# One scan of a decoder block on eight cores: GpSimd's products moved behind VectorE's masks, exponent rows made once per pair, and the scan entered on its data

## The chip, the cores and the metric

One Trainium2 chip, eight cores in two dies of four. Each core runs the same program on half of one of four sequences. The metric is the device time of the slowest core in microseconds, as the median of several runs. Engines are called by the names of the profile: PE is TensorE (PEld its weight loads), DVE is VectorE, ACT is ScalarE, POOL is GpSimd, SP is SyncE. An engine's name with a q behind it (POOLq) is that engine's queue.

## The reference, cut to what matters

Branch B of the layer is a state-space mixer. Its chunked scan is what the change touches:

```python
q, k, v, z, xbc, dt_raw, g_a, g_s = jnp.split(rmsnorm(h) @ w_in, offsets, axis=-1)
xs, bm, cm = jnp.split(silu(causal_depthwise_conv(xbc, conv_w, conv_b)), ...)
# in chunks of 128 tokens, 4 groups of 8 heads, a_cs = cumsum(dt * a_neg) in the chunk
y_diag = einsum('bcgels,bcsgep->bclgep', cb[:, :, :, None] * decay, xd)   # decay = exp(a_cs[l] - a_cs[s])
y_off  = einsum('bclgn,bcgepn,bcgel->bclgep', cc, prev_state, exp(a_cs))
y = y_diag + y_off + d_skip * xh
y = rmsnorm(y * silu(z), g_ssd)          # then @ w_ssd_br, gate, merge with the attention branch
```

A core has 1024 tokens (8 chunks) and all 32 heads (4 groups), so the scan is 32 steps, numbered n, with group g = n // 8 and chunk c = n % 8.

## The kernel before

The program has four stages. The first (to about 633 us in the profile) does the norm, the q, k, v projections, the sliding attention and the convolution of 44 blocks of channels, all interleaved by a list of ticks; a tick of the convolution is one projection of 512 tokens on PE. ACT writes the first tap, DVE adds three more in `taps` (L1367, both tensor inputs in SBUF), ACT takes a tanh (L1066) and DVE closes the block in `silu` (L1387). POOL copies three columns of halo (L1772, L1776) and issues every weight load (L1687). Barrier 1 (`barrier` and `all_ended`, L528) then holds every engine until all four have drained their queues.

The second stage is the scan. In step n the engines do, each in this order:

- PE: `z_tokens(n)` (L743, 16 products of 128x512, the z projection of one chunk), `x_tokens(n + 1)` (L719 to L721, turns), `decays(n + 1)` (L730, two products that give the exponents), `new_state(n)` (L753, not in the last chunk of a group), `y_off(n)` (L760), `y_diag(n)` (L771, L772, L775), and `v_turned(n - 2)` (L783).
- ACT: `state_bf16(n)` (L1116), `v_copy(n - 3)` (L1121), `z_tanh(n)` (L1125), `decay_exp(n + 1)` (L1131, L1137), `v_square(n - 1)` (L1141).
- DVE: `state_add(n - 1)` (L1442), `y_whole(n - 1)` (L1448, L1452), `masked(n)` (L1459, two mask products of 128x512 bf16 with both inputs in SBUF), `z_silu(n)` (L1465, one input in PSUM), `by_token(n + 1)` (L1475 to L1477, from PSUM).
- POOL: `state_decay(n)` (L1798), `gated(n - 1)` (L1808 y times z, L1811 times the gain; all in SBUF), `row_heads(n + 2)` (L1784, the rows of exponents for a step), now and then `skip_diagonal` (L1790, two products for a group) and two weight loads.

PSUM has eight banks. In the scan z has one bank (pb[3]), so `z_tokens(n)` waits until `z_silu(n - 1)` has read it; `v_turned` has pb[7]. Step 0 of the z projection runs before the barrier's wait on PE; the other steps' do not. `row_heads` runs 32 times, once per step, though its value depends only on the pair of groups (g // 2) and the chunk; it writes a ring of four tiles `Rq`. The order on each engine is written by hand; a wait is on a semaphore that counts. The step's engines meet here:

```python
e.wait_ge(s_D_act, db.freed(("D", n, q)))      # masked, DVE
...
e.wait_ge(s_mt, 2 * n + i // 2 + 1)            # y_diag, PE: first, then second mask product of the step
```

The third stage merges the branches (L577 on PE), the fourth is the feed-forward part, the last gate and the final norm; both are nearly all PE work.

## Time and profile before

| | us |
|---|---|
| median of 3 runs | 2429.5 (2425.78 to 2439.33) |
| span of the profiled execution, slowest core (core 1) | 2421.4 |
| median less this span (what lies around it, and the scatter of the runs) | 8.1 |
| spans of the eight cores | 2413.1 to 2421.4 |
| first stage's last projection ends, PE | about 633 |
| scan on PE, first z product of step 0 to the merge's first product | 633.5 to 829.8 |

The times of the runs are of whole executions; the profile is one more execution, of which the first to the last instruction of the slowest core is the span. The profiled execution has no time of its own beside that span, so a change is worked out on the span and carried to the median by the difference of 8.1 us. In timeline rows the columns are start, duration, engine, line, operation, shapes, count, and in brackets the idle time ahead with what ended it. A row with a count holds several instructions whose pipelined ends overlap.

### The profile page before, as it was taken

To read this page: it belongs to the slowest core of one execution; us is meant where nothing else is said; L and a number is where in the kernel's file an instruction comes from. 1 tells how busy PE (TensorE), PEld (TensorE's weight loads), DVE (VectorE), ACT (ScalarE), POOL (GpSimd) and SP (SyncE) were. 2 spreads that over 40 slices of the span, in tenths; PEclk is the share of its full clock that TensorE was granted. 3 is DMA by queue.
4 is the path that set the end of the run, shared out by engine and by line. 5 is a ranking of instruction groups with operands and counts; after the bars stand their busy time and mean duration, and the time that the engine had idled before them with its cause. 6 is when DMAs were issued, how large, how long until landed. Compare 5 with 4: busy or idle time off the path is not lost.

```text
span 2421.4 us, 33856 instructions; the slowest of 8 cores (2413.1 to 2421.4 us)
## 1 busy us (share of the span) xinstructions
PE 2288.4 (95%) x12050; PEld 1092.2 (45%) x12050; DVE 1095.8 (45%) x1659; ACT 638.5 (26%) x1074; POOL 636.9 (26%) x681
## 2 busy tenths in 40 slices
PE   5979999989899999999999999999999999999995
PEld 3435445544455544444444444444444444444442
DVE  4684778777799611211133342321322312315546
ACT  3324555566577601010111100000000000002332
POOL 0450000000288611111123212022021021124665
PEclk8989999999899999999999999999999999999997
DMA  9334304322222343444375274334344344363503
GB/s 242 122 72 70 58 16 88 69 44 53 55 41 41 57 92 62 79 78 87 70 184 112 44 127 82 70 71 86 70 80 77 70 75 82 70 121 54 88 18 122
DMA packets 34180, 193.72 MB, mean 80 GB/s; under 512 B 4064, under 2 KB 6496, under 8 KB 15072
## 3 DMA queue, kind: packets, MB, share of 16 engines
q0 software_dynamic: 23360, 154.94, 35.1%
q1 hardware_dynamic: 10656, 36.61, 4.6%
q8 instruction: 101, 1.65, 0.3%
q14 instruction: 63, 0.52, 0.1%
HBM read 336.89 MB, written 8.39 MB: 143 GB/s over the span
## 4 chain that ended last, share of the span: by engine, by line
PE 84%; DVE 8%; issue 3%; ACT 3%; POOL 1%; DMA 0%; DVEq 0%; SPq 0%; ACTq 0%; POOLq 0%
PE pb L577 49%; PE pb L939 12%; PE pb L585 11%; PE pb L743 3%; DVE arena L1344 2%; PE pb L632 1%; DVE arena L1620 1%; DVE arena L1459 1%; PE pair L672 1%; DVE arena L1367 1%; ACT arena L1075 1%; PE pair L670 1%; PE pb L623 1%; DMA arena<-xq 0%; DVE arena L1475 0%
## 5 line engine op out<-in xcount | busy, mean ns | idle before, releaser
L577 PE MATMUL pb<-arena 128*128 128x512 bf16 x5632 | 1224.6, 379 | 7.9 <-ACT arena L1292 4.2
L577 PEld LDWEIGHTS pb<-arena 128*128 128x128 bf16 x5632 | 551.0, 98 | 675.7 <-issue 14.9
L585 PE MATMUL pb<-arena 128*128 128x512 bf16 (+1 forms) x1760 | 404.8, 385 | 19.5 <-DVE arena L1344 13.3
L939 PE MATMUL pb<-arena 128*128 128x512 bf16 x1408 | 305.2, 379 | 7.9 <-DVE arena L1652 6.7
L585 PEld LDWEIGHTS pb<-arena 128*128 128x128 bf16 x1760 | 168.7, 100 | 219.4 <-issue 43.9
L1277 ACT ACTIVATE arena<-pb 128x512 f32<-128x512 f32 x88 | 52.2, 597 | 785.5 <-DVE pb L1631 785.4
L1612 DVE TENSOR_TENSOR arena<-pb,arena 128x512 f32<-128x512 f32 x224 | 154.8, 691 | 225.4 <-PE pb L939 152.1
L939 PEld LDWEIGHTS pb<-arena 128*128 128x128 bf16 x1408 | 137.2, 98 | 176.0 <-issue 11.7
L1631 DVE TENSOR_TENSOR pb<-pb,arena 128x512 f32<-128x512 f32 x120 | 83.7, 699 | 265.6 <-PE pb L577 265.3
L1367 DVE SCALAR_TENSOR_TENSOR arena<-arena 128x1024 f32<-128x1024 f32 x132 | 169.5, 1284 | 27.9 <-ACT arena L1059 18.0
L1876 POOL TENSOR_TENSOR arena<-arena 128x512 f32<-128x512 f32 x88 | 111.2, 1264 | 234.7 <-ACT arena L1277 234.7
L1652 DVE TENSOR_TENSOR arena<-pb,arena 128x512 bf16<-128x512 f32 x88 | 60.9, 692 | 245.3 <-PE pb L577 241.5
L1859 POOL TENSOR_TENSOR arena<-arena 128x512 f32<-128x512 f32 x90 | 114.6, 1273 | 81.6 <-ACT arena L1257 80.5
L1241 ACT ACTIVATE arena<-pb 128x512 f32<-128x512 f32 x64 | 38.2, 597 | 327.3 <-PE pb L577 327.3
L743 PE MATMUL pb<-arena 128*128 128x512 bf16 x512 | 116.9, 382 | 0.5 <-issue 0.5
L1257 ACT ACTIVATE arena<-arena 128x512 f32<-128x512 f32 x96 | 60.3, 628 | 164.7 <-DVE arena L1612 162.1
L1603 DVE TENSOR_TENSOR arena<-pb,arena 128x512 f32<-128x512 f32 x32 | 22.1, 692 | 179.8 <-PE pb L577 179.8
L1687 POOL DMA_DIRECT2D arena<-w_in x52 | 28.6, 551 | 258.0 <-PE pb L585 133.7
L1053 ACT ACTIVATE arena<-pb 128x512 f32<-128x512 f32 x88 | 52.8, 600 | 150.4 <-PE pb L585 150.4
L1596 DVE TENSOR_TENSOR arena<-pb,arena 128x512 f32<-128x512 f32 x32 | 22.1, 692 | 133.5 <-PE pb L577 133.5
L743 PEld LDWEIGHTS pb<-arena 128*128 128x128 bf16 x512 | 48.6, 98 | 55.1 <-issue 2.6
L1687 POOL DMA_DIRECT2D arena<-w_up x22 | 11.7, 532 | 227.4 <-PE pb L939 119.0
(205 smaller groups left out, 2079.3 us busy)
## 6 DMA issues: line engine op xcount, KB each, us to landing
arena<-w_in POOLq DMA_DIRECT2D x52, 1024.0 KB, 9.3
arena<-w_gate POOLq DMA_DIRECT2D x22, 1024.0 KB, 8.5
arena<-w_up POOLq DMA_DIRECT2D x22, 1024.0 KB, 8.6
arena<-w_down POOLq DMA_DIRECT2D x20, 1024.0 KB, 7.6
arena<-xq SPq DMA_DIRECT2D x4, 2048.0 KB, 15.9
arena<-xpq SPq DMA_DIRECT2D x4, 2048.0 KB, 10.8
arena<-w_ssd_br POOLq DMA_DIRECT2D x8, 1024.0 KB, 8.5
arena<-w_o POOLq DMA_DIRECT2D x8, 1024.0 KB, 12.8
```

The costliest lines, as they stand in the source:

```text
L577: ins = e.matmul(out=bk[:, 0:MW], lhsT=wb[:, k, cb * 128:(cb + 1) * 128], rhs=src[:, k, tg * MW:(tg + 1) * MW], start=(k == 0), stop=(k == ...
L585: ins = e.matmul(out=bk[:, 0:b - a], lhsT=wb[:, k, cb * 128:(cb + 1) * 128], rhs=src[:, k, a:b], start=(k == 0), stop=(k == KC - 1))
L743: ins = e.matmul(out=bk, lhsT=UT[:, k, cs], rhs=w[:, k], start=(k == 0), stop=(k == KC - 1))
L939: ins = e.matmul(out=bk[:, 0:MW], lhsT=wdn[cp][0][:, k, cb * 128:(cb + 1) * 128], rhs=ACTT[:, ring + k, tg * MW:(tg + 1) * MW], start=(k = ...
L1053: e.activation(out=pre[n % NB][:, 3 + tg * MW:3 + (tg + 1) * MW], in_=pacc.bank(key)[:, 0:MW], func=AF.Copy).then_inc(s_pacc_act, 1)
L1257: e.activation(out=sq[i % 2], in_=H[:, m, tg * MW:(tg + 1) * MW], func=AF.Square, scale=D ** -0.5).then_inc(s_hq, 1)
L1367: ins = e.scalar_tensor_tensor(out=cacc[s], in0=pre[s][:, j:j + TK], scalar=C("convw", blk * 4 + j, blk * 4 + j + 1), in1=cacc[s], op0=ALU ...
L1612: e.tensor_tensor(out=hv, in0=acc.bank(key)[:, 0:MW], in1=hv, op=ALU.add).then_inc(s_acc_dve, 1)
L1631: e.tensor_tensor(out=bk, in0=bk, in1=rsH[:, tg, :], op=ALU.mult).then_inc(s_gn, 1)
L1652: e.tensor_tensor(out=ACTT[:, ring + pp * 2 + cb, tg * MW:(tg + 1) * MW], in0=acc.bank(key)[:, 0:MW], in1=sgf[cb][tg], op=ALU.mult).then_i ...
L1859: e.tensor_tensor(out=ssum[:, tg, :], in0=ssum[:, tg, :], in1=sq[i % 2], op=ALU.add).then_inc(s_hs, 1)
L1876: e.tensor_tensor(out=sgf[cb][tg], in0=sgf[cb][tg], in1=rsH[:, tg, :], op=ALU.mult).then_inc(s_sr, 1)
```

## The change

Four edits, all in and around the scan:

1. `gated(n - 1)` on POOL is issued only after both mask products of step n are done (`s_mt` at 2n + 2).
2. The rows of exponents are made once per pair of groups and chunk, 16 times in place of 32, in eight tiles. The first four are made in the first stage at ticks 72 to 75 of the convolution, the next four in steps 0 to 3, and the second pair's eight in steps 8 to 15.
3. The scan is entered on its data: ACT and DVE no longer wait at barrier 1, PE waits for the last releases of the banks and for the blocks that step 0 reads, and `skip_diagonal(0)` moves on POOL from behind the barrier to in front of its drain. POOL and SP still wait for all four engines. Tiles move so that what is written early lies where only attention had data.
4. The z product of step 1 goes to pb[7] and runs in front of the loop, behind `decays(0)`; the loop's z products begin with step 2.

```diff
@@ -298,17 +300,18 @@
         A.lo = P0
         Sd = A.lo_alloc([128, 512], F32)
         grow = [A.lo_alloc([128, 512], F32) for _ in range(2)]
-        eD = [A.lo_alloc([128, 4, 128], BF16) for _ in range(2)]
         MT = [A.lo_alloc([128, 4, 128], BF16) for _ in range(2)]
         vg = [A.lo_alloc([128, 512], BF16) for _ in range(2)]
-        NR = 4
-        Rq = [A.lo_alloc([128, 4, 128], BF16) for _ in range(NR)]
+        Rq = [dtv_w[:, k * NT * 32:(k + 1) * NT * 32].bitcast(BF16).rearrange("p (h l) -> p h l", h=4) for k in (1, 3, 4, 7)]
+        Rq += [A.lo_alloc([128, 4, 128], BF16) for _ in range(NT - 4)]
         xd = [A.lo_alloc([128, 512], BF16) for _ in range(2)]
         xw = [A.lo_alloc([128, 512], BF16) for _ in range(2)]
-        zt = A.lo_alloc([128, 512], F32)
         yt = [A.lo_alloc([128, 512], F32) for _ in range(2)]
         zz = [A.lo_alloc([128, 512], F32) for _ in range(2)]
         vv = [A.lo_alloc([128, 512], F32) for _ in range(2)]
+        assert A.lo >= ATT0
+        zt = A.lo_alloc([128, 512], F32)
+        eD = [A.lo_alloc([128, 4, 128], BF16) for _ in range(2)]
         assert A.lo <= P1, (A.lo, P1)
         A.lo = P0
         dr = A.lo_alloc([128, NT, 128], F32)
@@ -461,6 +464,10 @@
         rsb = Banks(pb[6:7], s_rss, {"act": s_rss_act})
         acc = Banks(pb[0:4], s_acc, {"act": s_acc_act, "dve": s_acc_dve})
         aux = Banks(pb[4:7], s_aux, {"act": s_aux_act, "dve": s_aux_dve})
+        def z_bank(n):
+
+            return pb[7] if n == 1 else zb.bank(("z", n))
+
         PLAN = []
         CH = {}
         LAST = []
@@ -510,6 +517,7 @@
         AT_TICK = {t + 6: n // 4 for t, n in SC_TICK.items() if n % 4 == 3}
         LR_TICK = {DTM + 6 + 3 * i: i for i in range(4)}
+        RQ_TICK = {DTM + 18 + c: c for c in range(4)}
         NS = 4 * NT
         NCH = FF // 128
         FGROUPS = [(0, NCH % 8)] if NCH % 8 else []
@@ -723,11 +731,11 @@
                 def decays(n):
                     g, c = n // NT, n % NT
-                    e.wait_ge(s_R, n + 1)
+                    e.wait_ge(s_R, g // 2 * NT + c + 1)
                     for q in range(2):
                         j = 32 * ((2 * g + q) % 4)
                         bk = claim(db, ("D", n, q), "act")
-                        e.matmul(out=bk[:, 0:512], lhsT=expL[j:j + 24, g // 2, c, :], rhs=Rq[n % NR][j:j + 24].rearrange("p h l -> p (h l)"), start=True, stop=True).then_inc(s_D, 1)
+                        e.matmul(out=bk[:, 0:512], lhsT=expL[j:j + 24, g // 2, c, :], rhs=Rq[c][j:j + 24].rearrange("p h l -> p (h l)"), start=True, stop=True).then_inc(s_D, 1)
                 zw = {}
@@ -738,7 +746,12 @@
                         zw[g] = [chunk(("z", 2 * g + i), "w_in", 0, KC, OFF_Z + g * 512 + i * 256, OFF_Z + g * 512 + (i + 1) * 256)[1] for i in range(2)]
                         assert zw[g][0] % 2 == 0
                     w = wpair[zw[g][0] % NW // 2].rearrange("p (t k c) -> p k t c", t=2, k=KC)
-                    bk = claim(zb, ("z", n), "dve").rearrange("p (t c) -> p t c", t=2)
+                    if n == 1:
+                        zb.claim(("z", n), "dve")
+                        bk = z_bank(n)
+                    else:
+                        bk = claim(zb, ("z", n), "dve")
+                    bk = bk.rearrange("p (t c) -> p t c", t=2)
                     for k in range(KC):
                         ins = e.matmul(out=bk, lhsT=UT[:, k, cs], rhs=w[:, k], start=(k == 0), stop=(k == KC - 1))
                     ins.then_inc(s_z, 1)
@@ -778,6 +791,8 @@
                 def v_turned(n):
                     e.wait_ge(s_vg, n + 1)
+                    if n == 0:
+                        e.wait_ge(s_z_dve, zb.freed(("z", 1)))
                     bk = claim(vtb, ("vt", n), "act").bitcast(BF16)
                     for i in range(4):
                         ins = e.transpose(out=bk[:, i * 128:(i + 1) * 128], in_=vg[n % 2][:, i * 128:(i + 1) * 128], identity=identb)
@@ -855,11 +870,18 @@
                 e.drain().then_inc(s_end["pe"], 1)
                 e.wait_ge(s_st_dve, stb.given["dve"])
                 z_tokens(0)
-                all_ended(e, 1)
+                e.wait_ge(s_pacc_act, pacc.given["act"])
+                e.wait_ge(s_pacc_dve, pacc.given["dve"])
+                e.wait_ge(s_silu, 1 + max(q for q in range(NPB, NCB) if CONVB[q][1] in (0, 1, 2, 3, 16, 20)))
                 x_tokens(0)
                 decays(0)
+                e.wait_ge(s_paux_act, paux.given["act"])
+                e.wait_ge(s_paux_dve, paux.given["dve"])
+                z_tokens(1)
+                e.wait_ge(s_pair_act, prb.given["act"])
+                e.wait_ge(s_silu, NCB)
                 for n in range(NS):
-                    if n >= 1:
+                    if n >= 2:
                         z_tokens(n)
                     if n + 1 < NS:
                         x_tokens(n + 1)
@@ -1206,8 +1228,8 @@
                         e.wait_ge(s_st_dve, g + 1)
                         e.activation(out=Sbf[:, g, :], in_=S32[:, g, :], func=AF.Copy).then_inc(s_sb, 1)
                 tanh_half(NCB - 1)
-                barrier(e, "act", 1)
-
+                e.drain().then_inc(s_end["act"], 1)
+                e.wait_ge(s_paux, paux.filled(("at", NT - 1)))
                 z_tanh(0)
                 decay_exp(0)
                 for n in range(NS):
@@ -1565,7 +1587,9 @@
                         if a >= 1:
                             silu(a - 1)
                 silu(NCB - 1)
-                barrier(e, "dve", 1)
+                e.drain().then_inc(s_end["dve"], 1)
+                e.wait_ge(s_paux, paux.filled(("at", NT - 1)))
+                e.wait_ge(s_dt2, 10)
                 z_silu(0)
                 by_token(0)
                 for n in range(NS + 1):
@@ -1712,6 +1736,12 @@
                     e.wait_ge(s_paux_dve, paux.freed(("rot", r)))
                     e.tensor_tensor(out=dst, in0=r1[:, 0:ncols], in1=r2[:, 0:ncols], op=ALU.add).then_inc(s_rope, 1)
+                def row_heads(p, c):
+
+                    if p:
+                        e.wait_ge(s_D, db.filled(("D", NT + c, 1)))
+                    e.tensor_tensor(out=Rq[c], in0=bc(expR[:, p, c, :].unsqueeze(1), [128, 4, 128]), in1=bc(quadb.unsqueeze(2), [128, 4, 128]), op=ALU.mult).then_inc(s_R, 1)
+
                 def rows_of_a(i):
                     hf, c0 = i // 2, i % 2 * 4
@@ -1757,6 +1787,12 @@
                     open_rope = (what, a, b) if what in ("q", "k", "kp") else None
                     if t + 1 in LR_TICK:
                         rows_of_a(LR_TICK[t + 1])
+                    if t in RQ_TICK:
+                        e.wait_ge(s_lr, 4)
+                        e.wait_ge(s_paux, paux.filled(("lr", 3)))
+                        e.wait_ge(s_dt1, 4 + 4)
+                        e.wait_ge(s_dt2, 4 + 6)
+                        row_heads(0, RQ_TICK[t])
                     if what == "x":
                         tag, blk = CONVB[a]
                         if b == 0:
@@ -1775,13 +1811,6 @@
                             e.wait_ge(s_pacc_act, pacc.freed(("x", a, b)))
                             e.tensor_copy(out=halo[:, blk, 0:3], in_=pre[a % NB][:, TK:TK + 3]).then_inc(s_halo, 1)
                 early_weights(NTK)
-                barrier(e, "pool", 1)
-
-                def row_heads(n):
-                    g, c = n // NT, n % NT
-                    if n >= NR:
-                        e.wait_ge(s_D, db.filled(("D", n - NR, 1)))
-                    e.tensor_tensor(out=Rq[n % NR], in0=bc(expR[:, g // 2, c, :].unsqueeze(1), [128, 4, 128]), in1=bc(quadb.unsqueeze(2), [128, 4, 128]), op=ALU.mult).then_inc(s_R, 1)
                 def skip_diagonal(g):
                     if g >= 2:
@@ -1810,16 +1839,20 @@
                     e.wait_ge(s_v, n + 1)
                     e.tensor_tensor(out=vg[s], in0=vv[s], in1=grow[g % 2], op=ALU.mult).then_inc(s_vg, 1)
-                row_heads(0)
+                e.wait_ge(s_paux, paux.filled(("at", NT - 1)))
                 skip_diagonal(0)
-                row_heads(1)
+                barrier(e, "pool", 1)
                 for n in range(NS + 1):
                     if n < NS and n % NT < NT - 1:
                         state_decay(n)
+                    if n < NS:
+                        e.wait_ge(s_mt, 2 * n + 2)
                     if n >= 1:
                         gated(n - 1)
-                    if n + 2 < NS:
-                        row_heads(n + 2)
+                    if n < 4:
+                        row_heads(0, n + 4)
+                    elif NT <= n < 2 * NT:
+                        row_heads(1, n - NT)
                     if n < NS and n % NT == 5 and n // NT + 1 < 4:
                         skip_diagonal(n // NT + 1)
                     if n < NS and n % NT == 1 and n >= NT:
```

## Rows read from the trace of the kernel before

**Rows 1.** The page, profiled execution of core 1.
```profile
span 2421.4 us, 33856 instructions; the slowest of 8 cores (2413.1 to 2421.4 us)
```

**Rows 2.** Windows of the scan's entry and of its steady part; busy us by engine.
```profile
633.50:657.30 23.80, 15.11 (x92) 7.65 (x93) 16.46 (x23) 10.40 (x17) 11.49 (x11) 0.71 0.32 66
663.16:824.40 161.24, 156.81 (x1289) 87.16 (x1287) 147.75 (x278) 123.00 (x250) 139.07 (x122) 1.00 0.22 41
```

**Rows 3.** Timeline of PE: z products of steps 1, 2, 3, 23, 24, 30, 31.
```profile
650.77 4.83 PE L743 MATMUL pb<-arena 128*128 128x512 bf16 x16
...
657.30 3.62 PE L743 MATMUL pb<-arena 128*128 128x512 bf16 x16
...
663.16 3.61 PE L743 MATMUL pb<-arena 128*128 128x512 bf16 x16
...
778.85 3.61 PE L743 MATMUL pb<-arena 128*128 128x512 bf16 x16
...
784.18 3.62 PE L743 MATMUL pb<-arena 128*128 128x512 bf16 x16
...
818.84 3.62 PE L743 MATMUL pb<-arena 128*128 128x512 bf16 x16
...
824.39 3.62 PE L743 MATMUL pb<-arena 128*128 128x512 bf16 x16
```

**Rows 4.** The mask products' line: duration min/median/max in ns, and who waited.
```profile
L1459 DVE TENSOR_TENSOR arena<-arena x64: 417/419/2490, 647.3 to 827.9; 128x512 bf16<-128x512 bf16 x64
...
  PE pair L771: 4.4, 7
```

**Rows 5.** Timeline of DVE and POOL around a stretched pair of masks.
```profile
666.87 0.75 DVE L1459 TENSOR_TENSOR arena<-arena 128x512 bf16<-128x512 bf16 x2
...
671.83 2.32 DVE L1459 TENSOR_TENSOR arena<-arena 128x512 bf16<-128x512 bf16 x2
...
671.41 1.05 POOL L1798 TENSOR_TENSOR arena<-arena 128x512 f32<-128x512 f32 x1
672.41 1.45 POOL L1808 TENSOR_TENSOR arena<-arena 128x512 f32<-128x512 f32 x1
```

**Rows 6.** Groups of 657.3 to 824.4: ACT's z tanh and what it waits for.
```profile
L1125 ACT ACTIVATE arena<-pb 128x512 f32<-128x512 f32 x29 | 17.3, 597 | 16.9 <-PE pb L743 16.5
```

**Rows 7.** Timeline of the barrier and the entry, all engines.
```profile
633.59 0.53 POOL L1687 DMA_DIRECT2D arena<-w_in  x1 [8.10 <-PE pb L585]
...
635.17 4.06 DVE L1367 SCALAR_TENSOR_TENSOR arena<-arena 128x1024 f32<-128x1024 f32 x3 [2.40 <-ACT arena L1059]
...
640.57 1.23 DVE L1387 SCALAR_TENSOR_TENSOR arena<-arena 128x1024 bf16<-128x1024 f32 x1 [0.19 <-ACT arena L1066]
...
643.49 0.58 PE L719 MATMUL pb<-arena 128*128 128x128 bf16 x4 [6.37 <-POOLq L528]
...
644.19 0.69 DVE L1465 SCALAR_TENSOR_TENSOR arena<-arena,pb 128x512 f32<-128x512 f32 x1 [2.40 <-ACT arena L1125]
...
644.73 2.03 POOL L1790 TENSOR_TENSOR arena<-arena 128x512 bf16<-128x512 bf16 x2
...
646.13 0.28 DVE L1477 TENSOR_TENSOR arena<-pb,arena 128x128 bf16<-128x128 f32 x1
```

**Rows 8.** The queue instructions of the barriers' line, durations in ns.
```profile
L528 POOLq DRAIN  x2: 4479/7132/9785, 633.6 to 1207.0; - x2
L528 DVEq DRAIN  x2: 715/985/1255, 640.6 to 1221.0; - x2
```

**Rows 9.** Windows of the entry; the share before DMA's is PE's granted clock.
```profile
640.00:642.00 2.00, 0.00 (x0) 0.00 (x0) 1.60 (x2) 0.39 (x1) 0.00 (x0) 0.50 0.38 78
...
652.00:654.00 2.00, 2.00 (x8) 0.81 (x7) 1.88 (x3) 0.12 (x1) 1.52 (x2) 0.69 0.00 0
```

**Rows 10.** Timeline of the convolution where the first exponent rows would be made.
```profile
564.60 4.07 DVE L1367 SCALAR_TENSOR_TENSOR arena<-arena 128x1024 f32<-128x1024 f32 x3 [0.24 <-ACT arena L1059]
...
572.79 0.16 DVE L1410 TENSOR_TENSOR arena<-pb,arena 128x4 f32<-128x4 f32 x1 [1.31 <-PE pb L694]
```

More of the change, by code:

```diff
@@ L232, in build @@
         cacc = [A.lo_alloc([128, TK], F32) for _ in range(NB)]
+        ATT0 = A.lo
         attE = [A.lo_alloc([128, 4, 256], BF16) for _ in range(2)]
@@ L243, in build @@
         A.lo = P3
-        dtv_m = A.lo_alloc([128, 8, NT, 32], F32)
+        dtv_w = A.lo_alloc([128, 8 * NT * 32], F32)
+        dtv_m = dtv_w.rearrange("p (k t h) -> p k t h", k=8, t=NT)
         expL = A.lo_alloc([128, 2, NT, 128], BF16)
@@ L1124, in z_tanh @@
                     e.wait_ge(s_z, zb.filled(("z", n)))
-                    e.activation(out=zt, in_=zb.bank(("z", n))[:, 0:512], func=AF.Tanh, scale=0.5).then_inc(s_zt, 1)
+                    e.activation(out=zt, in_=z_bank(n)[:, 0:512], func=AF.Tanh, scale=0.5).then_inc(s_zt, 1)
                 def decay_exp(n):
@@ L1464, in z_silu @@
                         e.wait_ge(s_v, n - 1)
-                    e.scalar_tensor_tensor(out=zz[n % 2], in0=zt, scalar=1.0, in1=zb.bank(("z", n))[:, 0:512], op0=ALU.add, op1=ALU.mult).then_inc(s_z_dve, 1)
+                    e.scalar_tensor_tensor(out=zz[n % 2], in0=zt, scalar=1.0, in1=z_bank(n)[:, 0:512], op0=ALU.add, op1=ALU.mult).then_inc(s_z_dve, 1)
                 def by_token(n):
```

## The prediction

> **What bounds the kernel now.** I read the page first: a span of 2421.4 us on core 1 [rows 1]. The change works in the scan and just ahead of it, so I cut that stage in windows. From the z product of step 3 to that of step 31, PE is busy 156.8 of 161.2 us at the full clock, with DVE at 147.8 and POOL at 139.1 [rows 2]. The reader is to see there that PE has little air left, which caps what an edit on POOL can give. The entry, 633.5 to 657.3 us, is the opposite: PE is busy 15.1 of 23.8 us, at a mean clock of 0.71 [rows 2].
>
> Then the timeline of PE gives the pitch of a step [rows 3]. Where nothing holds it, a step takes 824.39 - 818.84 = 5.55 us, and 784.18 - 778.85 = 5.33 us where a group's last chunk (no `new_state`) leads into the next group. Between the starts of steps 3 and 31 lie 28 steps, 25 of the first kind and 3 of the second: 25 x 5.55 + 3 x 5.33 = 154.7 us. They took 161.2, so 6.5 us are stalls.
>
> The mask products' line says where they come from. A mask product takes 417 ns at best and up to 2490 ns, and PE's `y_diag` waited for one 7 times, 4.4 us in all [rows 4]; the other 2.1 us are shorter delays of the same steps. The timelines of DVE and POOL side by side show the cause. The pair at 666.87 took 0.75 us. The pair at 671.83 took 2.32 us, until 674.15, and beside it POOL ran its `state_decay` and then the first product of `gated`, which ended at 673.86 and itself took 1.45 us [rows 5]. Each of the two engines waits for the other's instruction.
>
> The barrier is the last view. DVE's last `silu` ends at 641.80, but PE goes on at 643.49 behind an idle time of 6.37 us that a queue instruction of POOL ended [rows 7]. That is POOL's drain: 9785 ns from 633.6, so until 643.4, while DVE's ends with its last instruction (1255 ns from 640.6) [rows 8]. POOL had sent a weight load at 633.59 [rows 7] and did nothing else; its drain holds everyone.
>
> **Edit 1, the gated products behind the masks.** POOL's two products move from beside the masks to behind them, where DVE does `z_silu` and `by_token`, which read PSUM. In a steady step, counted from the end E of PE's z product, DVE's masks lie at about E + 4.9 to 5.7 (0.6 tanh, 0.6 `z_silu`, 1.5 `by_token`, 0.6 `state_add`, 1.4 `y_whole`, with handoffs), and PE needs the first at E + 5.55 + 1.1 = E + 6.65, the 1.1 being the short products between z and `y_diag`. So unstretched masks leave 1.0 us of slack and the stall goes: gain up to 6.5. POOL behind the masks needs 2 x 1.3 for `gated`, so it is free at E + 8.4; `state_decay` may only start behind the next `state_add`, E + 9.2, and ends at 10.3, just ahead of the next masks at 10.4. In the steps where `skip_diagonal` (2.0 us, [rows 7]) or two weight loads follow as well, POOL is late and meets the masks. That is 6 steps; four of them stay within the slack of 1.0, and one or two (step 13 has exponent rows too) exceed it by up to 1. I leave 1.0 us for them: gain 5.5, bounds 0 (the stretch only moves) and 6.5.
>
> The Trainium skill ("SBUF — State Buffer", section "Who interferes with whom") says that a DVE instruction with two SBUF inputs contends with a GpSimd instruction that reads SBUF, and that the second to issue is blocked until the first ends. The trace agrees for the masks (419 against 2490 ns). By that rule `z_silu` and `by_token` are free of it, and the moved `skip_diagonal` of edit 3 is not: it would cost 1.0 us there, and nothing without the rule.
>
> **Edit 2, the exponent rows.** 32 x 1.04 us of POOL become 16, of which 4 lie in the convolution and 12 in the scan. POOL isn't the bound, so the 16 saved are worth nothing themselves; they make the room used above. The four in the convolution meet DVE's taps at 564.60, three products of two SBUF inputs. Nothing on POOL runs beside taps in this trace, so I bound it: 0 if they don't block each other, 4 x 1.04 = 4.2 if each delays DVE and DVE sets the pace. It doesn't: DVE waits 1.31 us for PE in each such block [rows 10], and the ticks spread the four over two blocks. I take 0, hidden behind that idle time; without that cover it would be 2 to 4 us.
>
> **Edit 3, entering on data.** DVE starts `z_silu(0)` behind its own `silu`, at 641.9 in place of 644.19 [rows 7]; ACT's last tanh of the stage ends by 640.4 (`silu` waited for it, [rows 7]), so the z tanh and the exponents of step 0 are ready in time. Against it stands the moved `skip_diagonal(0)`: after the weight load it would run from 634.1 to 636.2 and DVE's last taps begin at 635.17 [rows 7], on the path that ends in the last `silu`. If taps and POOL block each other as the masks do, that costs one POOL product, 1.0 us; the bounds are 0 and 1.0, and I take 1.0, since the operand pattern is that of the masks. Call the start of `z_silu(0)` T: 641.9 + 1.0 = 642.9. POOL still drains until 643.4; its first `state_decay` is then ready at 644.5 and is wanted at about T + 4.6 = 647.5, so that wait is hidden.
>
> **Edit 4, one z product ahead.** z of step 1 (4.83 us before, [rows 3]) moves into PE's hole behind z of step 0. From T on DVE sets the entry. `by_token(0)` ends at T + 2.2 (644.19 to 646.41 in rows 7), the masks of step 0 follow at once, and those of step 1 start one DVE cycle later, less the `z_silu` that lies between them otherwise: 671.83 - 666.87 = 4.96 [rows 5], less 0.6, so T + 6.6. PE then does `y_diag(1)` and can start the z product of step 2 at T + 8.3 = 651.2. Before, that product started at 657.30 [rows 3]. Gain of edits 3 and 4 so far: 6.1 us.
>
> From it goes the clock. PE idles from about 641.3 (633.5 + 3.6, some 0.7 for `x_tokens(0)` and `decays(0)`, and 3.5) to T + 2.2 = 645.1, then works in pieces. Before, idle since 637, it stood at 0.50 (1.2 GHz) at 640 to 642, and came back only inside 652 to 654, a window that PE filled [rows 9]; z of step 1 paid 4.83 - 3.62 = 1.2 us for that [rows 3]. Now z of step 2 stands in that place. Bounds: 0 if the clock holds, 3.6 if all of its 3.62 us run at half the clock. I take 1.2, the nearest row. Net of the entry: 6.1 - 1.2 = 4.9.
>
> **The sum.** 4.9 + 5.5 + 0 = 10.4 us, a span of 2411.0. The merge and all behind it are PE work that starts as soon as the scan ends, and their weights are loaded in the same order relative to it, so it arrives at the end. With the 8.1 us between this span and the median: 2429.5 - 10.4 = 2419.1, rounded 2419.
>
> **The rivals.**
> A. All costs stay away (no block by `skip_diagonal`, the clock holds, no leftover stall): 10.4 + 1.0 + 1.2 + 1.0 = 13.6, so 2415.9. For it: all three were taken from the nearest row, none is seen. Against: the idle time of 3.7 us on PE.
> B. The steady part gains nothing: `state_decay` and exponent rows, not `gated`, are what stretches the masks, or late POOL work meets each pair. Gain 4.9, so 2424.6. For it: in rows 5 the stretch begins under `state_decay`. Against: that one was late only because POOL was full.
> C. The entry's gain is lost: the clock stays low for the whole z product of step 2 (3.6) and the taps wait in the convolution as well (4.2). Gain 10.4 - 2.4 - 4.2 = 3.8, so 2425.7.
> D. Slower. The wait makes `v_square(n - 1)` late; it stands on ACT in front of `state_bf16(n + 1)` and `z_tanh(n + 1)`. ACT waits 16.5 us over 29 steps for PE's z product ahead of its tanh [rows 6], 0.57 us per step. `gated` now ends 2.7 us behind the masks and ACT needs 0.8 + 0.6 + 0.6 more before the tanh, which then is due about 0.6 to 0.7 us before z is. If vg came 1.7 us later than that in each step, the tanh would be 1.0 late; with the 1.0 of DVE's slack gone too, PE would be held. The kernel gets slower once these 28 steps take over 161.2 + 4.9 = 166.1 us, a mean pitch of 5.93; at 6.3 us it is 28 x 6.3 - 166.1 = 10.3 us slower, 2439.8.
> A change below 0.5% of the median, 12.1 us, is about what a measurement of this kernel can't tell from none; my forecast lies within it.
>
> **Chances.** Forecast case (gain 8 to 12.5) 0.50; A 0.22; B 0.11; C 0.10; D 0.07. A straddles the line of 12.1 us, and the forecast case reaches it with the scatter of a median, so faster 0.30, same 0.64, slower 0.06. The range leaves out D and the far end of A: 2412 to 2427, which takes in A to C with 1 to 3 us of scatter between medians of runs.
>
> **What the profile would show.** Masks all near 0.42 us but for a handful; `y_diag`'s waits for them near 0 instead of 4.4 us; 28 steps in 155 to 156.5 us. Two z products back to back from 633.5; `z_silu(0)` 1 to 2.3 us earlier; z of step 2 at 650 to 652 and longer than 3.6 us. One of the last taps 1 us longer than 1.28. POOL's drain still ends near 643.4 with nobody but POOL and SP behind it. Wrong if: masks still stretched (B), z of step 2 near 7 us (C), or ACT's tanh later than its z product with PE waiting for `z_silu` (D).

## The result, and the profile after

Over 20 runs each the medians are 2435.4 us before and 2428.8 us after. Runs in which a die was disturbed are left out of the comparison, and they are many here; without them the ratio is 0.9953 (95% interval 0.9931 to 0.9975). On the 2429.5 us shown before, that is 11.4 us less (6.1 to 16.8), or 2418.1 us; the forecast was 10.4 less, 2419.1. The interval excludes a change of zero, but at 0.47% the gain lies just within the 0.5% that counts as the same.

The page of the changed kernel, and two rows of its view by cores (span, mean granted clock):

```profile
span 2428.1 us, 33654 instructions; the slowest of 8 cores (2405.5 to 2428.1 us)
PE 2294.1 (94%) x11837; PEld 1099.1 (45%) x12050; DVE 1089.5 (45%) x1659; ACT 634.4 (26%) x1074; POOL 617.0 (25%) x665
core 0: 2428.1 us, clock 0.970
core 4: 2405.5 us, clock 0.985
```

Core 0 began the z product of step 0 some 19 us later than core 4; that arose ahead of everything the change touches. So I read core 4, and measure intervals inside the scan. The steady one agrees over all eight cores to 0.1 us, whether they start the scan early or late; the entry doesn't, and its ranges are given. "z0" is the start of the z product of step 0, and so on. The same two windows as in [rows 2]:

```profile
628.63:646.21 17.58, 13.45 (x93) 7.03 (x93) 14.83 (x23) 10.66 (x19) 6.17 (x7) 0.90 0.41 90
651.91:810.55 158.64, 156.95 (x1288) 86.46 (x1286) 141.43 (x278) 119.21 (x250) 117.78 (x104) 1.00 0.21 42
```

The entry, z0 to z2, went from 23.80 us (core 1) to 17.58 us; the medians over the cores are 23.98 and 17.84. The steady 28 steps went from 161.24 to 158.64. The window between, z2 to z3, is 5.70 us (651.91 - 646.21), after 663.16 - 657.30 = 5.86. The sum z0 to z31 is 181.9 us on core 4, and 190.9 on core 1 of the trace of before: 9.0 us. Core 4 against core 4 it is 8.7, and by the medians 8.9. The z products, beside [rows 3]:

```profile
628.63 3.61 PE L756 MATMUL pb<-arena 128*128 128x512 bf16 x16 [0.47 <-issue]
...
632.83 3.63 PE L756 MATMUL pb<-arena 128*128 128x512 bf16 x16
...
646.21 3.61 PE L756 MATMUL pb<-arena 128*128 128x512 bf16 x16
```

Two stand back to back at the front, and the third runs in 3.61 us, at full clock. The mask products' line and who waited for it, beside [rows 4]:

```profile
L1481 DVE TENSOR_TENSOR arena<-arena x64: 411/420/1261, 640.5 to 814.0; 128x512 bf16<-128x512 bf16 x64
...
  POOL arena L1837: 35.5, 28
...
  PE pair L784: 0.7, 1
```

The longest mask product fell from 2490 to 1261 ns, and PE's wait for one from 4.4 us in 7 places to 0.7 in one. But of the 28 pairs of the steady part 13 still take over 1 us, where 10 did before; they are shorter now (at most 2.32 us against 2.85). POOL's `gated` waits 35.5 us for the masks, as the edit says. It holds others in turn: ACT's `v_square` waited 28.5 us for `gated` in that part, 10.7 us before. What that costs is shown below. The timeline of the entry, beside [rows 7]:

```profile
628.71 0.53 POOL L1711 DMA_DIRECT2D arena<-w_in  x1 [8.09 <-PE pb L593]
629.25 2.04 POOL L1819 TENSOR_TENSOR arena<-arena 128x512 bf16<-128x512 bf16 x2
630.29 4.87 DVE L1389 SCALAR_TENSOR_TENSOR arena<-arena 128x1024 f32<-128x1024 f32 x3 [2.40 <-ACT arena L1081]
...
636.49 1.23 DVE L1409 SCALAR_TENSOR_TENSOR arena<-arena 128x1024 bf16<-128x1024 f32 x1 [0.19 <-ACT arena L1088]
...
638.07 0.69 DVE L1487 SCALAR_TENSOR_TENSOR arena<-arena,pb 128x512 f32<-128x512 f32 x1 [0.35 <-issue]
...
639.06 1.04 POOL L1827 TENSOR_TENSOR arena<-arena 128x512 f32<-128x512 f32 x1 [7.76 <-POOLq L536]
```

`z_silu(0)` (L1487) starts 9.44 us after z0; the forecast was 642.9 - 633.5 = 9.4. `skip_diagonal(0)` (L1819) runs beside the taps, which take 4.87 us in place of 4.06. POOL still sits behind its queue's drain (L536), and on this core comes out with time to spare:

```profile
L536 POOLq DRAIN  x2: 4479/7174/9869, 628.8 to 1193.2; - x2
```

`z_silu(0)` starts 9.4 us after z0 on all sixteen cores of two profiles of this kernel. z0 to z2 is 17.6 us on six of them. On six more it is 17.8 to 17.9, and on four 18.4. On these four the drain ended later (it took 11.4 us on core 1), `state_decay(0)` met the masks of step 0, and they took 1.61 us in place of 0.76.

### The profile page after: what moved, and what is told of

Same layout as the page of the kernel before. It is cut to its first block, busy times and chain, and to the rows that moved or that the text cites. A ratio compares the mean times of both kernels' runs of the same rounds, so it can differ in the third digit from the quotient of the medians.

```text
span 2428.1 us, 33654 instructions; the slowest of 8 cores (2405.5 to 2428.1 us)
## 1 busy us (share of the span) xinstructions
PE 2294.1 (94%) x11837; PEld 1099.1 (45%) x12050; DVE 1089.5 (45%) x1659; ACT 634.4 (26%) x1074; POOL 617.0 (25%) x665
## 4 chain that ended last, share of the span: by engine, by line
PE 83%; DVE 8%; issue 4%; ACT 3%; POOL 1%; DMA 0%; DVEq 0%; SPq 0%; ACTq 0%; POOLq 0%
PE pb L585 49%; PE pb L961 12%; PE pb L593 12%; PE pb L756 2%; DVE arena L1366 2%; PE pb L640 1%; DVE arena L1389 1%; DVE arena L1644 1%; PE pair L680 1%; PE pair L678 1%; PE pb L631 1%; ACT arena L1097 1%; DVE arena L1481 1%; DVE arena L1497 1%; DMA arena<-xq 0%
## 5 line engine op out<-in xcount | busy, mean ns | idle before, releaser
L585 PEld LDWEIGHTS pb<-arena 128*128 128x128 bf16 x5632 | 551.5, 98 | 676.6 <-issue 16.8
L1636 DVE TENSOR_TENSOR arena<-pb,arena 128x512 f32<-128x512 f32 x224 | 154.7, 691 | 225.4 <-PE pb L961 152.1
L1389 DVE SCALAR_TENSOR_TENSOR arena<-arena 128x1024 f32<-128x1024 f32 x132 | 172.2, 1304 | 27.6 <-ACT arena L1081 17.7
L1366 DVE SCALAR_TENSOR_TENSOR arena<-arena 128x256 bf16<-128x256 f32 x128 | 70.6, 622 | 0.8
## 6 DMA issues: line engine op xcount, KB each, us to landing
arena<-xpq SPq DMA_DIRECT2D x4, 2048.0 KB, 10.5
```

Source lines behind the costliest of these rows:

```text
L585: ins = e.matmul(out=bk[:, 0:MW], lhsT=wb[:, k, cb * 128:(cb + 1) * 128], rhs=src[:, k, tg * MW:(tg + 1) * MW], start=(k == 0), stop=(k == ...
L1366: ins = e.scalar_tensor_tensor(out=dst[:, k, q * 256:(q + 1) * 256], in0=xq[i % 3][:, k, :], scalar=C("gmix", k, k + 1), in1=rsq[i % 2], o ...
L1389: ins = e.scalar_tensor_tensor(out=cacc[s], in0=pre[s][:, j:j + TK], scalar=C("convw", blk * 4 + j, blk * 4 + j + 1), in1=cacc[s], op0=ALU ...
L1636: e.tensor_tensor(out=hv, in0=acc.bank(key)[:, 0:MW], in1=hv, op=ALU.add).then_inc(s_acc_dve, 1)
```

## The experiments

All are read by the same two intervals. Steps 3 to 31 without any stall would take 154.7 us. Where a kernel's cores differ, the range over all of them stands.

| kernel | z0 to z3, us | z3 to z31, us |
|---|---|---|
| before | 29.4 to 30.7 | 161.2 |
| after (two profiles) | 23.3 to 24.1 | 158.6 |
| before + edit 1 alone | 29.0 to 30.5 | 162.8 |
| before + rows once, in the scan | 29.4 to 30.6 | 159.4 (three cores 161.0) |
| after without edit 1 | 24.7 to 27.6 | 159.15 (two cores 160.6 to 160.9) |
| after, second pair's rows left out | 23.3 to 24.1 | 156.2 |
| after, barrier kept on ACT and DVE | 24.6 to 26.0 | 158.3 to 158.65 |
| after, z of step 1 back in the loop | 26.3 to 27.0 | 158.25 |
| after + three moves on POOL | 22.6 to 24.0 | 155.7 to 156.0 |
| the same without edit 1 | 24.8 to 27.2 | 154.75 |
| the same, edit 1 in steps 0 to 3 only | 22.5 to 24.2 | 155.0 to 156.0 |

**Edit 1 alone, in the kernel before.**

```diff
                         state_decay(n)
+                    if n < NS:
+                        e.wait_ge(s_mt, 2 * n + 2)
                     if n >= 1:
```

> The kernel before with edit 1 alone: the gated products wait for both mask products, all 32 sets of exponent rows stay in the scan, the barrier stays. Measured by the 28 steps from the start of the z product of step 3 to that of step 31: 161.2 us before, 158.6 after the whole change, 154.7 without a stall. Theory 1 (the gated products beside the masks made the stalls, and the exponent rows of each step only make POOL late for its state_decay): 158.5 to 160.5, since in the steps of the changed kernel that still have rows the pitch is 0.1 to 0.2 above 5.55. Theory 2 (what helped is the POOL work saved, not the wait): 161 or more. The entry, from the z product of step 0 to that of step 2, stays at 23.6 to 23.8.

Measured: 162.8 us, 1.6 worse than without it. My theory 1 failed here, and only theory 2's range holds. The masks' line of this kernel, and one step of it:

```profile
L1459 DVE TENSOR_TENSOR arena<-arena x64: 410/700/1259, 646.3 to 827.6; 128x512 bf16<-128x512 bf16 x64
...
  PE pair L771: 2.7, 6
```

```profile
697.39 1.03 POOL L1784 TENSOR_TENSOR arena<-arena 128x512 bf16<-128x512 bf16 x1
698.39 1.04 POOL L1798 TENSOR_TENSOR arena<-arena 128x512 f32<-128x512 f32 x1
...
699.05 0.99 DVE L1459 TENSOR_TENSOR arena<-arena 128x512 bf16<-128x512 bf16 x2
...
700.43 1.28 POOL L1808 TENSOR_TENSOR arena<-arena 128x512 f32<-128x512 f32 x1 [1.00 <-DVE arena L1459]
```

The median mask product is 700 ns here, against 419 in [rows 4]. The wait puts `gated` and the row of exponents late in the step, so `state_decay` runs straight behind the row and reaches into the masks. The long stretches are gone, and shorter ones take their place: 25 of the 28 pairs take over 1 us, where 10 did. Not all of the loss lies in the masks. In steps 7, 15 and 23, 0.8 us each is lost on the way over ACT that the next but one run shows.

**Rows once, without edit 1.** The kernel before with one row per pair and chunk, made inside the scan (the main lines; the eight tiles come with them).

```diff
-                    if n + 2 < NS:
-                        row_heads(n + 2)
+                    if n + 2 < NT:
+                        row_heads(0, n + 2)
+                    elif NT <= n < 2 * NT:
+                        row_heads(1, n - NT)
```

> The kernel before with the rows of exponents made once per pair and chunk, all inside the scan (steps 0 to 5 and 8 to 15), no wait added, the barrier kept. So far: 161.2 us for the 28 steps before, 162.8 with the wait alone, 159.15 (undisturbed cores) in the changed kernel without the wait. Theory 5 (the saved rows are the gain, since a full POOL is what puts state_decay and gated beside the masks): 159 to 159.6. Rival (the entry on data, which shifts the engines against each other, gives it): 161. Entry unchanged, 23.6 to 24.3.

Measured: 159.4 us on five cores, 1.8 less than before, and 161.0 to 161.1 on three. Step 10 took 7.6 to 7.8 us on all eight. It shows what is left without the wait:

```profile
697.70 1.04 POOL L1784 TENSOR_TENSOR arena<-arena 128x512 bf16<-128x512 bf16 x1
698.69 1.12 POOL L1688 DMA_DIRECT2D arena<-w_in  x2
699.82 1.06 POOL L1798 TENSOR_TENSOR arena<-arena 128x512 f32<-128x512 f32 x1
700.82 1.27 POOL L1808 TENSOR_TENSOR arena<-arena 128x512 f32<-128x512 f32 x1
```

```profile
694.45 0.75 DVE L1460 TENSOR_TENSOR arena<-arena 128x512 bf16<-128x512 bf16 x2
...
700.00 3.79 DVE L1460 TENSOR_TENSOR arena<-arena 128x512 bf16<-128x512 bf16 x2
```

```profile
704.54 5.30 PE L744 MATMUL pb<-arena 128*128 128x512 bf16 x16
```

A row and two weight loads make `state_decay` late. It starts at 699.82, ahead of the masks at 700.00, `gated` follows at once, and the pair takes 3.79 us instead of 0.75. The 161.0 of three cores is something else, and no sign for the rival. Behind the wait in step 10 the granted clock fell on them, and the z product of step 11 took 5.1 to 5.3 us (granted clock 0.68 over it on core 1) where the other five needed 3.61.

**After without edit 1.**

```diff
                         state_decay(n)
-                    if n < NS:
-                        e.wait_ge(s_mt, 2 * n + 2)
                     if n >= 1:
```

> The changed kernel without edit 1: gated is issued as soon as its inputs are there. Theory 1: the stalls come back where gated falls beside the masks, 28 steps in 160 to 161.5 us. Theory 2 (the saved exponent rows alone gave the gain): 158.6 or less. Entry unchanged at 17.6.

Measured: 159.15 us against 158.64 steady, between the ranges of the two theories, and 1.4 us or more lost at the entry, which was expected unchanged. (On two cores the clock fell behind step 10 as above: 160.6 and 160.9.) So with rows once in place the wait is worth 0.5 in the steady part. POOL and DVE at two places of this kernel:

```profile
644.05 1.83 DVE L1481 TENSOR_TENSOR arena<-arena 128x512 bf16<-128x512 bf16 x2
...
683.57 0.76 DVE L1481 TENSOR_TENSOR arena<-arena 128x512 bf16<-128x512 bf16 x2
```

```profile
644.34 1.26 POOL L1837 TENSOR_TENSOR arena<-arena 128x512 f32<-128x512 f32 x1 [0.48 <-DVE arena L1474]
...
683.98 1.47 POOL L1837 TENSOR_TENSOR arena<-arena 128x512 f32<-128x512 f32 x1 [0.83 <-DVE arena L1474]
```

Both engines are released by the same `y_whole` (L1474). In a steady step `gated` starts 0.41 us behind the masks; it is then POOL's product that waits (1.47 us in place of 1.26), and the masks take 0.76. At the entry it starts 0.29 us behind, gets in between the two masks, and they take 1.83. A `gated` with `state_decay` well ahead of it was never what stretched the masks in the steady part.

The 0.5 is a difference of two larger sums. By the pitches of the steps the wait saves 3.3 us in steps 6, 10, 16 and 22, where POOL is late, and costs 2.8 in others. Of the cost, 0.3, 0.8 and 0.6 us fall on steps 7, 15 and 23, the last chunk of a group, where the step is short (5.33 us, and the kernel without the wait keeps to it). In step 23 of the changed kernel the masks take 0.76 us, and it still comes 0.6 late:

```profile
767.12 1.28 POOL L1840 TENSOR_TENSOR arena<-arena 128x512 bf16<-128x512 f32 x1
768.49 0.63 ACT L1163 ACTIVATE arena<-arena 128x512 f32<-128x512 f32 x1 [1.88 <-POOL arena L1840]
...
770.87 0.69 DVE L1487 SCALAR_TENSOR_TENSOR arena<-arena,pb 128x512 f32<-128x512 f32 x1 [0.98 <-ACT arena L1147]
...
771.71 3.61 PE L756 MATMUL pb<-arena 128*128 128x512 bf16 x16 [0.32 <-DVE arena L1487]
```

The late second product of `gated` (L1840) holds `v_square` (L1163), behind which ACT's z tanh (L1147) is late, so `z_silu` (L1487), and at last PE's next z product.

**After, with the second pair's rows left out.** The rows of groups 2 and 3 are not made; the decays of those steps use the first pair's and no longer wait for others.

```diff
-                    elif NT <= n < 2 * NT:
-                        row_heads(1, n - NT)
```

> The changed kernel with the second pair's exponent rows left out of steps 8 to 15 (the scan's second half then uses the first pair's rows, so part of the computation is left out). Theory 3 (those rows make POOL late, so that state_decay and skip_diagonal meet the masks): the stalls of steps 8 to 16, 2.5 us, shrink to under 0.8, 28 steps in 156.3 to 157. Rival (the wait of gated itself leaves ScalarE or VectorE late): stalls stay, 158 or more.

```profile
652.79:808.99 156.20, 155.77 (x1288) 86.43 (x1286) 136.84 (x278) 120.21 (x250) 109.42 (x96) 1.00 0.24 42
```

Measured: 156.20 us, as theory 3 has it. The eight rows that remain in steps 8 to 15 cost 158.64 - 156.20 = 2.4 us. The steps' pitches in the changed kernel say the same: from z10 to z16 they are 5.77, 5.68, 5.69, 5.94, 6.42 and 6.10, together 2.5 us above 5.55 (5.33 for the last).

**After, with the barrier kept on ACT and DVE.**

```diff
-                e.drain().then_inc(s_end["dve"], 1)
-                e.wait_ge(s_paux, paux.filled(("at", NT - 1)))
+                barrier(e, "dve", 1)
```

(ACT in the same way.)

> The changed kernel with barrier 1 kept on ScalarE and VectorE, PE still free to run z of step 1 in its hole. Theory 4 (the barrier's end, POOL's drain, is about 1.3 us later than VectorE's own end in the changed kernel, and the z product ahead gave the rest): entry of 18.8 to 19.2 us against 17.6. Rival (the barrier held most of the gain): entry 21 or more.

Measured: z0 to z2 is 18.9 to 20.5 us (median 19.4), against 17.6 to 18.4 (median 17.8); three cores lie within the 18.8 to 19.2 that was expected. The z tanh waits for the barrier, and `z_silu(0)` with it:

```profile
643.75 0.69 DVE L1486 SCALAR_TENSOR_TENSOR arena<-arena,pb 128x512 f32<-128x512 f32 x1 [1.56 <-ACT arena L1147]
```

It starts 10.5 to 11.4 us after z0, as the length of POOL's drain varies over the cores (9.5 to 10.4 us), and not 9.4. Dropping that wait gives 1.3 us or more, 1.6 by the medians.

**After, with z of step 1 back in the loop.**

```diff
-                z_tokens(1)
...
-                    if n >= 2:
+                    if n >= 1:
```

> The changed kernel with the z product of step 1 back in the loop. VectorE starts the scan at the same time, but PE does this product after y_diag of step 0. From the start of z of step 0 to that of step 2 it took 17.6 us; one more step of PE work, or of VectorE where that is longer, comes on top: 17.6 + 3.5 (z at the full clock) to 17.6 + 5 = 21.1 to 22.6 if the product ahead was worth its PE time, with the clock low for longer. Rival (VectorE sets the entry and the product hides behind it): under 19.

Measured: z0 to z2 takes 20.7 to 21.5 us, 3.0 more than after by the medians. This is the largest piece at the entry. Over z0 to z31 it is 184.7 us against 182.1, 2.6 of the 8.9, and the kernel without edit 1 loses about as much there (185.1).

**Three moves on POOL**, which the runs above point to: `skip_diagonal(0)` ahead of the weight load, the second pair's rows in steps where POOL does little else, and the two products of a later `skip_diagonal` in two steps.

```diff
+        ROWS_2 = [8, 10, 12, 15, 16, 18, 19, 20]
...
-                early_weights(NTK)
...
                 skip_diagonal(0)
+                early_weights(NTK)
...
-                    elif NT <= n < 2 * NT:
-                        row_heads(1, n - NT)
-                    if n < NS and n % NT == 5 and n // NT + 1 < 4:
-                        skip_diagonal(n // NT + 1)
+                    elif n in ROWS_2:
+                        row_heads(1, ROWS_2.index(n))
+                    if n < NS and n % NT in (5, 6) and n // NT + 1 < 4:
+                        skip_diagonal(n // NT + 1, ((dgh, dhi),) if n % NT == 5 else ((dgl, dlo),))
```

> The changed kernel with three moves on POOL: skip_diagonal(0) ahead of the last weight load, where VectorE has 2.4 us of idle time behind its taps, and no longer beside the last taps (they took 4.87 in place of 4.06 us); the second pair's rows spread over steps 8, 10, 12, 15, 16, 18, 19, 20; each later skip_diagonal split over two steps. Theory 3 (POOL's backlog, where three or more extra instructions follow one another, is the rest of the stalls): 28 steps in 156 to 157 us against 158.65, entry 0.8 us less on the undisturbed cores, 16.8. Rival (any row beside gated costs 0.14 wherever it stands): 157.5 to 158.

```profile
622.30 4.65 DVE L1390 SCALAR_TENSOR_TENSOR arena<-arena 128x1024 f32<-128x1024 f32 x3 [0.73 <-ACT arena L1082]
...
636.86 0.69 DVE L1488 SCALAR_TENSOR_TENSOR arena<-arena,pb 128x512 f32<-128x512 f32 x1 [0.35 <-issue]
```

Measured: 155.7 to 156.0 us steady, 2.9 less than after. Of the 1.0 us left, 0.6 is step 23, late over ACT as before. At the entry the stretched taps are now those of a block earlier, and `z_silu(0)` comes 636.86 - 628.24 = 8.62 us after z0 in place of 9.44. The 16.8 us expected for z0 to z2 were not met: it is 16.9 to 17.9. And on five of eight cores the z product of step 2 then took 4.1 to 4.8 us in place of 3.61. It had come forward into the low clock (granted clock 0.76 over it on core 1). So little of the 0.8 us is left at z3, 22.6 to 24.0 against 23.3 to 24.1.

**The same, without edit 1.**

> The three moves and no wait of gated at all. If the wait earns its place only at the entry (in the changed kernel without it z of step 2 came 1.3 us or more later and step 2 took 5.9 to 7.4 us): from z of step 0 to that of step 3 24.7 to 27 us against 22.9 to 23.8 with the wait in steps 0 to 3, and 28 steps in 155 to 156. If the moves alone cure the entry too: 23 to 24.

```profile
652.12 6.20 PE L757 MATMUL pb<-arena 128*128 128x512 bf16 x16
...
660.25:815.00 154.75, 152.52 (x1274) 86.40 (x1286) 132.98 (x278) 123.80 (x250) 119.96 (x102) 1.00 0.26 43
```

Measured: 154.75 us, which is 25 steps of 5.55 and 3 of 5.33 with nothing left to stall. The wait is not needed in a steady step at all. At the entry it is: z0 to z3 rises by 2 to 3 us. Up to 2.6 us of that are the clock's. The stretched masks of step 1 leave PE waiting, and the z product of step 2 takes 4.5 to 6.2 us on seven of eight cores.

**The same, with edit 1 in steps 0 to 3 only.**

```diff
-                    if n < NS:
+                    if n < 4:
                         e.wait_ge(s_mt, 2 * n + 2)
```

> The same with the wait of gated only in steps 0 to 3. In the changed kernel without the wait the steps without rows ran at 5.55 us all the same, so if the wait is needed only at the entry, 28 steps take 155.5 to 157 us, no more than with it. Rival (the wait keeps masks free throughout): 157.5 or more.

Measured: z0 to z3 22.5 to 24.0 us and 155.0 to 156.0 steady. It was then timed beside the changed kernel on one chip, in 5 rounds.

> The three moves on POOL with the wait of gated only in steps 0 to 3, timed. Against the kernel before the profile's parts give: 28 steps 161.2 to 155.0 to 155.9 us, entry to step 3 from 29.4 to 30.7 down to 22.9 to 23.8; sum 12 to 13.5 us, 0.9945 to 0.9950. If the scan's gain does not reach the end of the kernel: 0.998 or more.

> The changed kernel itself, timed on the same chip: 9 us by the parts of its profile, 0.9955 to 0.997, that is 3 us (0.1%) above the kernel with the moves.

Against the kernel before, this version's ratio is 0.9943 (0.9923 to 0.9963), and that of the changed kernel 0.9959 (0.9940 to 0.9978). The intervals overlap, so timing alone doesn't settle that it is the better of the two. The intervals of the scan do: on core 4 z0 to z31 takes 23.03 + 155.63 = 178.7 us, against 181.9.

## Why the prediction was right or wrong

**The entry ahead of the clock's term: right.** Forecast from z0 to z2 6.1 us less, measured 23.58 to 17.58 on core 4, 6.0, and 6.1 by the medians. T was met to 0.1 us. The parts were taken away one by one. By the medians of z0 to z2, z ahead is worth 3.0, no barrier on ACT and DVE 1.6, the wait 1.2. The forecast gave nothing at the entry to the wait by name; it used unstretched masks in step 1 (T + 6.6), and these are the wait's doing.

**`skip_diagonal(0)` beside the taps: right.** Forecast 1.0, measured 4.87 - 4.06 = 0.8. Putting it ahead of the weight load took those 0.8 away again (8.62 after 9.44).

**The four rows in the convolution: nothing on the path, but for a reason that has two halves.** They do block DVE; the taps beside two of POOL's products took 5.99 us, against 4.07 in [rows 10] (a third product ended just as they began):

```profile
559.71 5.99 DVE L1389 SCALAR_TENSOR_TENSOR arena<-arena 128x1024 f32<-128x1024 f32 x3 [0.24 <-ACT arena L1081]
559.79 2.03 POOL L1743 TENSOR_TENSOR arena<-arena 128x512 bf16<-128x512 bf16 x2
```

From the weight load just ahead of that block to z0 there are 628.63 - 558.11 = 70.52 us, and 70.51 in the trace of before. So DVE's 1.9 us stay in its idle time, as forecast. The Trainium skill ("SBUF — State Buffer", section "Who interferes with whom") has a DVE instruction with two SBUF inputs contend with a GpSimd one that reads SBUF, the first to issue keeping the other out. The trace agrees for taps (4.07 against 5.99) and masks, and who comes first is seen in the 0.29 and 0.41 us above.

**The clock: a term that was mis-sized.** I took 1.2 us for a z product of step 2 at a low clock. The granted clock (the share ahead of the last two numbers) in windows of core 4:

```profile
636.50:640.40 3.90, 0.00 (x0) 0.00 (x1) 3.43 (x6) 2.56 (x5) 1.04 (x1) 1.00 0.08 29
640.40:641.00 0.60, 0.57 (x8) 0.44 (x8) 0.55 (x2) 0.00 (x0) 0.00 (x0) 1.00 0.67 242
641.00:642.00 1.00, 1.00 (x4) 0.28 (x3) 1.00 (x3) 0.66 (x2) 0.64 (x1) 0.58 0.76 250
644.00:644.50 0.50, 0.50 (x4) 0.10 (x2) 0.39 (x1) 0.50 (x2) 0.50 (x1) 0.50 0.00 0
644.50:645.00 0.50, 0.50 (x4) 0.11 (x2) 0.50 (x2) 0.34 (x2) 0.02 (x1) 0.94 0.00 0
```

On this core PE idles 3.9 us at the full 2.4 GHz. The clock falls to 1.2 GHz after PE has resumed with short products, and is back before the z product of step 2 at 646.21. On core 0 it fell while PE idled (at 657.5, where PE resumed at 659.18) and was back at 664.3, with z2 at 665.21. There DVE waited for slow exponents, and z2 came 17.83 us after z0 in place of 17.58. The z product of step 2 took 3.6 us on all sixteen cores, so the term of 1.2 measured 0 to 0.3. The step that failed was to put the new z product where the one that paid had stood [rows 3, 9].

That it didn't pay is a matter of about a microsecond, and partly luck: the clock was back only 0.7 to 2.5 us ahead of it. In the kernels whose step 2 falls a little otherwise it does pay, up to 1.1 us with the three moves, 1.7 to 1.9 on three cores of after without edit 1, and up to 2.6 with the moves and no wait. The mechanism of the forecast stands; its place and size did not hold for this kernel.

**The steady part: the step that failed.** "Unstretched masks leave 1.0 us of slack and the stall goes" was given to edit 1, for 5.5 us, and "the 16 saved are worth nothing themselves" to edit 2. Measured: both edits together give 2.6 us (161.24 to 158.64), and the 28 steps that were to take 155 to 156.5 us take 158.6. Edit 1 alone costs 1.6. Edit 2 alone gives 1.8, and the wait on top of it 0.5. (Edit 2 takes 20 rows out of the scan, and not 16: four of those left lie in the convolution.) What stretches the masks in the kernel before is a full POOL: `state_decay` comes late, just ahead of the masks or between them, and `gated` follows into them. In all ten stretched pairs of the 28 steps before, `state_decay` starts from 0.46 us ahead of the masks to 0.94 behind their start. In the other 18 steps it starts over 1 us ahead or isn't there, and no pair is stretched, though `gated` is not ordered in them either. In an uncrowded step `gated` loses the race by itself. I had the row for that in hand, 671.41 for `state_decay` against 671.83 for the masks [rows 5], gave it to rival B, and priced POOL's late steps at 1.0 us in all. They cost 3.9: 2.5 in steps 10 to 15, most of them with one of the second pair's rows, 0.2 in steps 4 and 5 behind the first pair's last rows, and 1.2 in steps 6, 7, 22 and 23, behind a `skip_diagonal` (steps 5 and 21). Of these 3.9, 1.7 are lost in steps 7, 15 and 23, over the way that rival D names: a late POOL makes `gated` late there by way of the wait. Moving these away took 2.9 us off, and without the wait as well all 3.9.

**The sum.** 6.0 at the entry, 0.15 between, 2.6 steady: 8.8, and 8.7 to 9.0 from the sums z0 to z31. Forecast 10.4 was the entry's 6.1, less 1.2 that didn't come, and 5.5 that was 2.6. Two misses of opposite sign, -2.9 and +1.2, leave 1.7 too much. That the forecast came so near the measured time is to that extent luck: the largest term of the sum, 5.5, was twice what came. The timed runs can't show it, since 10.4 and 8.8 us both lie within the interval of 6.1 to 16.8. What arrives at the end is what the scan gained: the eight cores have a median span of 2417.75 us before and 2408.3 us after (second profile), 9.4 less.

**The rivals.** A's 13.6 needed all leftover stalls gone; of its conditions only the clock's came true, and that narrowly. B was half right, on the mechanism. C's clock and convolution costs didn't come in this kernel. D as a whole didn't happen, but its mechanism did in three steps of 28: in 7, 15 and 23 the tanh came late behind `v_square`, PE waited for `z_silu` in two of them (0.6 us), and the three pitches are 1.7 us above 5.33. Elsewhere the slack ahead of the tanh hid it.

## What to carry over

When two engines block each other's instructions, look at which instruction is late, not only at which pair overlaps: ask what an engine has queued ahead of the overlap, and take that away before adding a wait. A wait that orders one product pushes all behind it later, and it helped only once the work behind it was gone; where the race is lost by 0.1 us (the entry) it pays, where it is won it doesn't. Follow what the ordered product feeds, too: here `v_square` and the tanh behind it, which took back 1.7 us. A wait of some microseconds on PE can cost a second time, by the clock, in the product behind it, and not on every core. Price a moved wait with each of its two halves alone, and run each alone.

## What was not expected of the hardware

- Who is ahead in a pair that contends is settled by tenths of a microsecond. With `gated` issued 0.41 us behind the first mask the pair takes 0.76 us; with 0.29 us it takes 1.83; with `state_decay` 0.18 us ahead of it and `gated` behind, 3.79.
- In the profile an instruction that another engine blocks looks busy. The steady part's DVE busy time fell from 147.75 to 141.43 us with the same 278 instructions, and to 132.98 in the kernel with the three moves and without edit 1.
- A queue's drain on POOL lasted 9.8 us before and 9.9 after, although POOL's own products behind the weight load ended at 631.3 in the changed kernel. With the products ahead of the load (three moves) it lasted 9.8 as well. The load landed 8.5 us after its issue at 628.71, and the drain ended at 638.7, so it probably goes by the load; no run took the load away. On DVE the same instruction ends with the last product [rows 8].
- The granted clock did not fall at the same point of the same idle time. On core 4 it stood at 1.00 through 3.9 us of it and fell only behind it, to be back at about 644.5. On core 0 it fell within it, and was low for about twice as long. In the trace of before PE idled for 6.37 us, and the clock was at 0.50 from 640 to 652 and came back within 652 to 654 [rows 7, 9].
- The same step of 7.65 us, with the same waits of PE, was followed by a z product of 3.61 us on five cores and of 5.1 to 5.3 us on three (rows once, without edit 1).
